# Reordered norm tails, context squares and rotary turnings, and low parts of h on GpSimd

### What does this kernel compute?

```python
def swiglu(h, w_gate, w_up, w_down):
    return (jax.nn.silu(h @ w_gate) * (h @ w_up)) @ w_down

def half_ffn(x, shift, scale, gate, g, w_gate, w_up, w_down):
    h = rmsnorm(x, g) * (1 + scale) + shift
    return x + 0.5 * gate * swiglu(h, w_gate, w_up, w_down)

def rmsnorm(x, g):
    xf = x.astype(jnp.float32)
    y = xf * lax.rsqrt(jnp.mean(xf * xf, axis=-1, keepdims=True) + EPS)
    return (y * g.astype(jnp.float32)).astype(x.dtype)

def apply_axial_rope(x, cos, sin):
    xf = x.astype(jnp.float32)
    a, b, cc, d = jnp.split(xf, 4, axis=-1)
    rot = jnp.concatenate([-b, a, -d, cc], axis=-1)
    return (xf * cos + rot * sin).astype(x.dtype)
```

### Which lines change?

In `norm_tail` of both engines chunks 3 and 4 of stream 0 stand ahead of a weight split instead of behind it. In VectorE's `norm_start` chunk 7 stands ahead of the weight splits and of the second variance. ScalarE squares the context of FFN 4 at f0 = 16 of FFN 3's gate/up part instead of beside its first down unit. In the MLA mixer the duplication and turning of the rotary key come after the first query products, and each turning of a query part one group of products later. In FFN 0 to 3 and 7, the ones with one stream, GpSimd makes the low parts of h (110 of the 176), in its program ahead of the work that follows.

```diff
         self.latent_sum("kv", 7680 + 3 * S, 1, n)
-        self.q.wait_ge(*self.at("rope"))
-        self.q.wait_ge(*self.at("free", ("mla_kr", 0)))
...
+        def key_rope():
+            self.q.wait_ge(*self.at("rope"))
+            self.q.wait_ge(*self.at("free", ("mla_kr", 0)))
+            ps = self.bank("kr")
+            self.mm(ps[:, 0:n], b["dup"], b["kr"][0:ROPE, :], True, True, ("full", ("kr",)))
+            ps = self.bank("kr_turned")
+            self.mm(ps[:, 0:S], b["dup_rotate"], b["kr"][0:ROPE, 0:S], True, True, ("full", ("kr_turned",)))
+
+        def rotate(j):
+            self.q.wait_ge(*self.at("free", ("uq", j, 2)))
+            ps = self.bank("rotated", j)
+            self.mm(ps[:, 0:S], b["rotate"], b["spare"][:, 0:S], True, True, ("full", ("rotated", j)))
...
-            self.q.wait_ge(*self.at("free", ("uq", j, 2)))
-            ps = self.bank("rotated", j)
-            self.mm(ps[:, 0:S], b["rotate"], b["spare"][:, 0:S], True, True, ("full", ("rotated", j)))
+            if j:
+                rotate(j - 1)
+            else:
+                key_rope()
...
             self.mm3(ps[:, 0:n], w, (b["ckv_hi"], b["ckv_lo"]), True, True, *events)
+            if h == 1:
+                rotate(MLA_HEADS // 2 - 1)
...
+        self.rms_chunks(name, layer, shift, 0, (3, 4))
         self.take()
-        self.rms_chunks(name, layer, shift, 0, (3, 4))
...
                 if i == 0 and f0 == 4:
                     self.transpose_in("ctx", 1)
+                elif i == 3 and f0 == 16:
+                    for d in range(DC):
+                        self.feed_norm("ctx", d, (1,))
...
-        self.rms_chunks(name, name, layer, shift, 0, (5, 6))
+        self.rms_chunks(name, name, layer, shift, 0, (5, 6, 7))
         for _ in range(self.late):
             self.take()
         self.take(SPLIT_SLOTS - 1)
         self.variance(name, 1, ("mean", name, 1), 1.0, RMS_EPS, S)
-        self.rms_chunks(name, name, layer, shift, 0, (7,))
         self.newton(name, 1, S)
...
+                    done += 1
+                    if n == S:
+                        continue
                     self.q.wait_ge(*self.at("h_hi", i, f))
                     self.free(self.h_free)
...
+    def low_parts(self, i, h_free):
+        h_hi, h_lo = self.k.h_views(S)
+        for f in range(FC):
+            self.q.wait_ge(*self.at("h_hi", i, f))
+            for event in h_free:
+                self.q.wait_ge(*self.at(*event))
+            self.q.e.tensor_tensor(h_lo[:, f, :], self.m["stat"][:, 2 + f % 2, 0:S], h_hi[:, f, :].bitcast(F32),
+                                   ALU.subtract).then_inc(*self.mark("h_low", ("h", i, f)))
...
     def program(self):
+        self.low_parts(0, [])
+        self.low_parts(1, [("full", ("pool_out", DC - 1))])
+        self.low_parts(2, [("full", ("down", 1, 0, DC - 1))])
         self.normalise(self.k.dilated_attention())
+        self.low_parts(3, [("values", "dil", 15)])
         self.one_stream("ctx", 1)
...
         self.one_stream("rE", 0)
+        self.low_parts(7, [("values", "mla", 7)])
```

More of the change, by code:

```diff
@@ L1106, in ffn @@
                     self.take()
-                    if i == 3 and d0 == 0:
-                        self.context_norm(parts.index((f0, f1)))
+                    if i == 3 and d0 == 0 and f1 == last:
+                        self.context_norm()
                 layer = out_norm[0:2] == "ln"
@@ L1120, in ffn, with context_norm @@
         self.chunk_free = {}
[L1122 to L1130, removed]
+    def context_norm(self):
+        self.chunk_free = {}
+        self.root("ctx", 1, S)
+        self.rms_chunks("r40", 0, 0, 1, range(DC))
+        self.stat_free = self.tmp_free = [("in", "r40", DC - 1, 1)]
     def first_products(self):
@@ L1582, in norm_tail @@
         add(d0 + 1, 1)
+        self.rms_chunks(name, name, layer, shift, 0, (3, 4))
         self.take()
-        self.rms_chunks(name, name, layer, shift, 0, (3, 4))
         add(d0 + 2, 1)
@@ L1817, in ffn @@
                                            ALU.subtract).then_inc(*self.mark("h_lo", ("h", i, f)))
-                    done += 1
                 if i == 0 and f0 == 4:
@@ L1845, in ffn, with context_norm @@
                 self.h_free = [("full", ("down", i, g, DC - 1, 1))]
[L1847 to L1853, removed]
+    def context_norm(self):
+        self.rms_gain("ctx", 0, 0, 1)
+        self.variance("ctx", 1, ("mean", "ctx", 1), 1.0, RMS_EPS, S)
+        self.newton("ctx", 1, S)
+        self.rms_chunks("r40", "ctx", 0, 0, 1, range(DC))
+        self.stat_free = self.tmp_free = []
     def first_products(self):
@@ L2272, in __init__ @@
     def __init__(self, k, e):
-        self.k, self.q, self.mark, self.at = k, Line(e), k.marks.mark, k.marks.at
+        self.k, self.m, self.q, self.mark, self.at = k, k.m, Line(e), k.marks.mark, k.marks.at
     def normalise(self, att):
```

### What does the profiler show before the change?

How to read it: one execution, slowest core, us unless ns; L and a number is a source line. 1 busy time by engine, 2 the same in 40 slices (tenths; PEclk the granted TensorE clock), 3 DMA queues, 4 the chain that set the end, 5 groups by cost and what they waited for, 6 DMA issues and landing times.

```text
span 2933.8 us, 45051 instructions
## 1 busy us (share of the span) xinstructions
PE 2829.1 (96%) x19106; PEld 2586.9 (88%) x19106; DVE 1769.3 (60%) x2683; ACT 1150.9 (39%) x1847; POOL 150.2 (5%) x117
## 2 busy tenths in 40 slices
PE   9998999999999899899999999999999999989999
PEld 8998999999999799888889868888888888877899
DVE  7777776776455677765554544655547743364654
ACT  4435444444455544432223353322224222245443
POOL 0000000000122101000001031000000000000000
PEclk9999999999999899999999999999999999999999
DMA  9654665767544266443443401434433542232452
GB/s 302 215 190 130 207 217 171 229 218 232 173 146 144 72 227 212 149 160 114 157 129 113 131 31 58 142 124 144 139 112 129 168 155 92 77 93 75 157 182 94
DMA packets 409422, 441.00 MB, mean 150 GB/s; under 512 B 20418, under 2 KB 370054, under 8 KB 409094
## 3 DMA queue, kind: packets, MB, share of 16 engines
q1 hardware_dynamic: 409078, 437.67, 46.5%
q10 hardware_dynamic: 144, 0.46, 0.0%
HBM read 433.11 MB, written 4.98 MB: 149 GB/s over the span
## 4 chain that ended last, share of the span: by engine, by line
PE 82%; DVE 4%; ACT 2%; POOL 1%; issue 1%; POOLq 0%; DVEq 0%; ACTq 0%
PE bank L270 81%; PE bank L281 1%; DVE lo L1530 1%; POOL tmp L2295 1%; DVE tmp L1646 0%; DVE in_lo L1657 0%; ACT in_hi L990 0%; ACT hi L931 0%; DVE tmp L1878 0%; DVE soft L2021 0%; POOL work L2282 0%; DVE tmp L1900 0%; DVE stat L1631 0%; DVE stat L1633 0%; DVE stat L1628 0%
## 5 line engine op out<-in xcount | busy, mean ns | idle before, releaser
L270 PE MATMUL bank<-in_hi,hi 128*128 128x256 f32 (+1 forms) x3760 | 1195.8, 318 | 53.4 <-DVE in_lo L1657 22.7
L270 PE MATMUL bank<-in_lo,hi 128*128 128x256 f32 (+1 forms) x3760 | 1186.0, 315 | 0.0
L270 PE MATMUL bank<-in_hi,lo 128*128 128x256 f32 (+1 forms) x3760 | 1185.8, 315 | 0.0
L1530 DVE TENSOR_TENSOR lo<-raw,hi 128x1024 fp32r<-128x1024 f32 (+4 forms) x712 | 797.6, 1164 | 361.5 <-ACT hi L931 360.9
L931 ACT ACTIVATE hi<-raw 128x1024 fp32r<-128x1024 f32 (+4 forms) x712 | 673.0, 995 | 597.9 <-PE bank L270 568.6
L270 PEld LDWEIGHTS bank<-in_hi,hi 128*128 128x128 f32 x3760 | 726.2, 193 | 107.3 <-issue 36.4
L270 PEld LDWEIGHTS bank<-in_hi,lo 128*128 128x128 f32 x3760 | 726.1, 193 | 42.4
L270 PEld LDWEIGHTS bank<-in_lo,hi 128*128 128x128 f32 x3760 | 726.7, 193 | 41.3
L270 PE MATMUL bank<-h_hi,hi 128*128 128x256 f32 (+1 forms) x1608 | 502.0, 312 | 2.2 <-DVE h_lo L1951 2.1
L270 PE MATMUL bank<-h_hi,lo 128*128 128x256 f32 (+1 forms) x1608 | 499.1, 310 | 0.0
L270 PE MATMUL bank<-h_lo,hi 128*128 128x256 f32 (+1 forms) x1608 | 498.9, 310 | 0.0
(11 more groups left out here) (154 smaller groups left out, 1800.8 us busy)
## 6 DMA issues: line engine op xcount, KB each, us to landing
raw<-in_ffn_w_up SPq DMA_DIRECT2D x88, 1024.0 KB, 5.4
raw<-in_ffn_w_gate SPq DMA_DIRECT2D x87, 1024.0 KB, 5.4
raw<-in_ada_w SPq DMA_DIRECT2D x72, 1024.0 KB, 5.2
raw<-in_ffn_w_down SPq DMA_DIRECT2D x64, 1024.0 KB, 5.0
raw<-in_attn_w_qkv SPq DMA_DIRECT2D x36, 1024.0 KB, 5.0
raw<-in_ffn_w_down SPq DMA_DIRECT2D x20, 768.0 KB, 4.3
raw<-in_ab_w_in SPq DMA_DIRECT2D x8, 1024.0 KB, 5.5
raw<-in_ffn_w_down SPq DMA_DIRECT2D x15, 512.0 KB, 3.5
```

The source lines that it names most:

```text
L270: done = self.q.e.matmul(out, lhs, rhs, start=start, stop=stop)
L1530: self.q.e.tensor_tensor(lo[:, part], raw[:, part], hi[:, part].bitcast(F32), ALU.subtract).then_inc(*self.mark("lo_split", ("lo_half", j, ...
```

### How fast was the old version?

| | before |
|---|---|
| median of 3 runs | 2935.76 us (2933.73 to 2937.37) |
| profiled execution, time / span | 2935.6 / 2933.8 us |
| PE busy | 2829.1 us (96%), granted clock 0.984 |
| DVE (VectorE) busy | 1769.3 us (60%) |
| ACT (ScalarE) busy | 1150.9 us (39%) |
| POOL (GpSimd) busy | 150.2 us (5%), 117 instructions |
| low part of h, L1816, DVE | x176, 92.5 us, mean 526 ns |
| sum of squares, L2295, POOL, 128x256 | x65, 59.8 us, mean 920 ns |
| PE waits for the low parts of L1657, all | 22.7 us, 16 times |
| the same in 1140 to 1260 us (behind FFN 3 and ln5) | 4.4 us, once |
| the same in 2592 to 2660 us (MLA projections) | 2.8 us, 6 times |
| gate/up of FFN 3, last stretch of PE in the chain | 1016.02 to 1147.95 us |

### What was predicted before the run?

The prediction took TensorE to bound the kernel, busy 2829 of 2934 us. Its terms, 11 + 4 + 4 = 19 us, were cut to 18 for returning waits, giving 2918 us, range 2911 to 2927.

### What happened to the run time?

New time over old: 0.9922, so faster.

The changed kernel takes 2912.95 us, the median of four runs (2911.40 to 2913.48), beside 2935.62 us for the kernel before in the same comparison: ratio 0.9922, 95% interval 0.9905 to 0.9939. It is 22.7 us faster. The forecast was 2918 us, with 2911 to 2927 as its range.

A forecast was written before the change was run, and what follows sets the result against it.

The forecast's parts named there:

- Norm tails: Boundaries rA to rD: writing chunk 7 ahead of two weight splits, about 3 us earlier, cuts TensorE's waits; gain 11 us.
- the 15.5 us: TensorE's waits for low parts of late input chunks: 22.7 us less 4.4 behind ln5 and 2.8 in MLA.
- Rotary turnings: MLA mixer: waits of 3.6 + 1.8 us shrink to about 1 us, at the last turning only; gain 4 us.
- Context squares: FFN 3: earlier squares let GpSimd's seven sums end sooner, cutting the mean's wait of 4.8 us; gain 4 us.
- 0.4 us late: FFN 3: sums queued behind GpSimd's low parts end at 1160.7, where the mean is due at about 1160.3.
- Low parts of h on GpSimd: Single-stream FFNs: 110 low parts leaving VectorE give nothing by themselves, as TensorE does not wait for them.
- The feared case: GpSimd's 110 passes stretch VectorE's splits; eight down stages lose 2 to 3 us each: 2942 us; slower had chance 0.03.
- 1 taken off for returning waits: Whole kernel: some of the summed 19 us comes back as other waits, so 18 us.

### Why was the prediction right?

**Main cause.** The change made the kernel 22.7 us faster (2935.62 to 2912.95 us), mainly because TensorE waits far less for the last input chunks at the four boundaries rA to rD, where the next RMS norm of stream 0 runs beside stream 1's down products. These waits are gone at rA and rC (2.9 us each before) and shorter at rB (4.9 to 2.5 us) and at rD with the MLA projections (3.1 to 0.7 us). With the two moves in the norm tails alone the kernel took 2917.92 us, 16.6 less than before. The larger move is the low part of chunk 7 ahead of VectorE's weight splits: with chunks 3 and 4 put back behind their split, the kernel still took 2915.15 us.

**Norm tails, forecast 11 us: right mechanism, too small.** The prediction counted only waits. The waits for these low parts did fall by 10.6 us (22.7 to 12.1), as forecast, though the 15.5 us from which it took 11 were read wrongly: they hold a wait of 4.5 us at the norm ahead of FFN 7, which the change does not touch, and leave out one of 2.0 us at rD. The boundaries and the MLA projections had 13.8 us, of which 3.2 remain, so that the close hit of this term is in part luck. The term missed was the clock behind a wait: behind the wait of 2.65 us at rA the granted clock was 0.66 over 5 us, another 1.7 us lost, and windows at rC and rD showed the same loss. By the traces the tails gave 17.2 us: 10.4 of idle time, 5.1 of low clock, and 1.7 whose source is open. That the low clock follows from TensorE's standing still, and not from VectorE's order, is supported by filling the wait at rA and rC with 20 useless matmuls each: in the profiled execution the clock stayed 1.00 behind both, where without filling it fell at five of six, and the kernel took 2930.93 us instead of 2934.50, with more work. The Trainium skill, "TensorE: Matmul & The Clock Gate", section "Why this matters for your kernels", advises against idle gaps between bursts of matmuls, since TensorE falls back to half clock behind them. The trace agrees in kind, but the page warns only of gaps longer than the 2.65 us that were enough here.

**Rotary turnings, forecast 4 us: too small in the same way.** Moved alone they shortened the MLA mixer by 5.8 us (97.46 to 91.67). Waits fell by 2.8 us; windows that had 0.74, 0.84 and 0.73 of the clock went to 1.00, about 3.4 us. FFN 7 then took 0.9 us more, because the low clock behind the norm ahead of it lasted longer (25 matmuls at 0.50 in 5 us in the changed kernel, against 32 at 0.70); why it lasted longer was not tested. By the run times 4.5 us were gained in all.

**Context squares, forecast 4 us: wrong.** Two steps failed. First, the wait was misread: the longest wait for GpSimd's sums, 4.8 us, belongs to the norm of the latents near 1238 us and is still there; the one for the context sums was 3.4 us. Second, the prediction left VectorE out. From 1158 to 1189 us it works with almost no gap in both kernels: weight splits, context norm, splits, modulation products. With the sums out of the way TensorE waits for these products instead (1.6 us, new). Its idle time in FFN 3 fell by 1.5 us (7.61 to 6.12), and a window behind the new waits, at 0.66 of the clock, took 1.7 us back: FFN 3 took 214.40 us before and 214.43 after. The prediction had foreseen that the sums queue behind the low parts of h on GpSimd, but took that for harmless, 0.4 us late. In fact the sums then ran beside VectorE's modulation products and stretched six of them to 6.97 us, where they take 4.06 with the sums done earlier. With the squares moved early and the low parts left on VectorE, FFN 3 took 211.79 us: the gain was there, 2.6 us, and with the low parts on GpSimd it was lost, 1.0 us to longer idle time and 1.7 to the low clock. The idle time was the same in two executions of each kind. The low clock came in both with the low parts on GpSimd and in neither without, but these runs do not settle whether it always does.

**Low parts of h on GpSimd, forecast 0: right in the total, within noise.** With them back on VectorE the kernel took 2914.83 us, with an interval that overlaps with the changed kernel's. VectorE's busy time fell by 33 us (1769.3 to 1736.3) off the path. The 2.6 us in FFN 3 is the one effect of theirs that was traced to a cause; later stretches were 2.8 us shorter with them on GpSimd, with low clock at other moments. The feared case, 2 to 3 us lost in each of eight down stages, did not come: the low parts took 82.0 us on GpSimd in all, 745 ns each rather than the assumed 900.

That the forecast of 18 us fell only 4.7 short is partly luck, since its errors had both signs: 6 us and 2 us too little for tails and turnings, 4 too much for the squares, 1 taken off for returning waits, and 0.9 lost in FFN 7 that nobody expected. The measured time lies near the lower end of the range, 2911 to 2927 us.

### What carries over to other kernels?

Price a wait of the engine that bounds the kernel together with the granted clock in the windows behind it: here a wait of 2.65 us cost 4.4 in the kernel before, and useless matmuls put into the wait won back the second part in the execution that was profiled. Put the last pieces that the next product needs ahead of weight splits that it needs later. Work moved to an idle engine should be checked for what it pushes back in that engine's queue and for what then runs beside it.

### What did the runs show of the hardware that was not expected?

- GpSimd and VectorE slow each other. Six modulation products (128x512, both tensors in SBUF) took 4.06 us alone and 6.97 us beside GpSimd's sums; the seven sums took 8.34 us, 1.19 each, where undisturbed ones take 0.73. With the squares moved early the same seven sums took 7.92 us beside eight such products, which took 8.79 us against 5.38 for eight with GpSimd idle. The Trainium skill, "GPSIMD Engine Reference", section "1. Specifications", states that GpSimd shares its SBUF interfaces with VectorE and that VectorE instructions with two SBUF inputs contend; the trace agrees.
- The low clock behind a wait is no certainty. In three profiled executions with the full wait at rA and rC (the kernel before, with the rotary turnings alone moved, with the context squares alone moved) a window there fell below 0.9 at five of the six boundaries, and stayed at 1.00 at the sixth, behind the same 2.65 us. At rB, 4.9 us of waits in three pieces of 2.0 us at most left it at 1.00 in these three executions, and were followed by 0.82 and 0.84 in a fourth, the one with rA and rC filled. A single wait of 2.5 to 2.6 us at rB left it at 1.00 in the changed kernel and gave a window of 0.66 with the low parts of h back on VectorE. In no profiled execution with the wait at rA and rC removed, cut to 0.6 us or filled did a window behind them fall. What decides between the two was not tested.
- Identical stages differ from run to run by more than small changes are worth: FFN 3 took 214.27 to 216.56 us in the four executions in which its code was that of the kernel before.
